# Turning and retention of the first mixer in one stage, and one comparison of four on GpSimd in wide tiles of attention

## The diff under test

- The input projection takes the gate columns (block 3) before the value columns (block 2), and GpSimd multiplies the gate by the norm's gain there; before, VectorE did it in the retention stage.
- `phase_even_turn` is folded into `phase_retention`: one block. Scores of the first chunk come right after the turned keys. The decay mask of chunk c + 2 is applied in step c. The transposes of attention's queries lie between the chunks, in their own banks. The products for the state of the last chunk, which nobody reads, are no longer made.
- The sums of squares are made by ScalarE from PSUM, four per chunk with an accumulator; mean, root, scaling and gate follow chunk by chunk, and the scaling and the gate are one operation per head.
- In attention tiles of 512 and 384 keys VectorE makes three of the four comparisons and GpSimd one; the narrower tiles keep two and two.

```diff
-EVEN_ORDER = (5, 0, 1, 4, 2, 3)
+EVEN_ORDER = (5, 0, 1, 4, 3, 2)
...
+                sp.dma_start(gain[:, :], g.dram["ret_norm_g"].rearrange("h d -> (h d)").partition_broadcast(P)).then_inc(s.gain, 16)
...
+                pool.wait_ge(s.gain, 16)
+                for t in range(NT):
+                    pool.wait_ge(s.ev, 4 * EVEN_ORDER.index(3) + t + 1)
+                    gate = proj[:, t, 1536:2048]
+                    pool.tensor_tensor(gate, gate, gain[:, :], ALU.mult).then_inc(s.gated, 1)
...
-def phase_even_turn(g, proj, m):
+def phase_retention(g, proj, m, yT):
...
+        y = sb("y", [P, NT, RH * P])
+        junk = sb("junk", [P, P])
+        ss = sb("ss", [P, NT, RH])
+        rs = sb("rs", [P, NT, RH])
+        head = lambda h: slice(h * P, (h + 1) * P)
+        row_bank = (4, 5, 0, 1)
...
+                    if t < NT - 1:
+                        pool.tensor_tensor(m.kz[:, t, :].rearrange("p (h d) -> p h d", d=RDK), k,
+                                           const(g, "zeta").unsqueeze(2).broadcast_to([P, RH, RDK]), ALU.mult).then_inc(s.kz, 1)
+                pool.wait_ge(s.load, 96)
+                pool.tensor_copy(m.pos_row[:, :], m.pos_row_i[:, :])
                 pool.tensor_copy(m.expand[:, :].rearrange("p (q h) -> p q h", h=AH),
-                                 ident.unsqueeze(2).broadcast_to([P, P, AH])).then_inc(s.kz, 1)
...
+                def scores(c):
+                    if c >= 2:
+                        pe.wait_ge(s.decayed, c - 1)
+                    for h in range(RH):
+                        if c == 0:
+                            pe.wait_ge(s.ev_q, h + 1)
+                            pe.wait_ge(s.ev_k, h + 1)
+                        mm = pe.matmul(bank(g, c % 2)[:, head(h)], m.kT[:, h, c * P:(c + 1) * P],
+                                       m.qT[:, h, c * P:(c + 1) * P], start=True, stop=True)
+                    mm.then_inc(s.inner, 1)
+                    if c < NT - 1:
+                        pe.wait_ge(s.kz, c + 1)
+                        if c >= 2:
+                            pe.wait_ge(s.state, RH * (c - 1))
+                        for h in range(RH):
+                            mm = pe.matmul(bank(g, 4 + c % 2)[:, head(h)], m.kz[:, c, head(h)],
+                                           proj[:, c, 1024 + h * P:1024 + (h + 1) * P], start=True, stop=True)
+                        mm.then_inc(s.u, 1)
+                def queries(r):
+                    if r == 0:
+                        pe.wait_ge(s.ev_k, RH)
+                    if r >= 2:
+                        pe.wait_ge(s.qa_even, r - 1)
+                        pe.wait_ge(s.qa_odd, r - 1)
+                    turn(6 + r % 2, [proj[:, t, QA + r * P:QA + (r + 1) * P] for t in range(NT)]).then_inc(s.qa, 1)
+                def rows(c):
+                    for h in range(RH):
+                        pe.wait_ge(s.yn, RH * c + h + 1)
+                        tr = pe.transpose(bank(g, row_bank[c])[:, head(h)], y[:, c, head(h)], ident)
+                    tr.then_inc(s.ytr, 1)
...
+                scores(0)
+                queries(0)
+                for c in range(NT):
+                    if c + 1 < NT:
+                        scores(c + 1)
+                    pe.wait_ge(s.decayed, c + 1)
+                    if c >= 2:
+                        pe.wait_ge(s.y_out, c - 1)
+                        pe.wait_ge(s.sq, RH * (c - 1))
+                    if c == 1:
+                        pe.wait_ge(s.qx, RH)
+                    if c:
+                        pe.wait_ge(s.state, RH * c)
+                    for h in range(RH):
+                        yb = bank(g, 2 + c % 2)[:, head(h)]
+                        mm = pe.matmul(yb, inner[:, c % 2, head(h)], proj[:, c, 1024 + h * P:1024 + (h + 1) * P],
+                                       start=True, stop=(c == 0))
+                        if c:
+                            mm = pe.matmul(yb, m.qxT[:, h, c * P:(c + 1) * P], state[:, h, :], start=False, stop=True)
+                    mm.then_inc(s.y, 1)
+                    if c + 1 < NT:
+                        queries(c + 1)
+                pe.wait_ge(s.qa_even, 3)
+                pe.wait_ge(s.qa_odd, 3)
+                turn(6, [proj[:, t, KA:VA] for t in range(NT)], DH).then_inc(s.ka, 1)
+                pe.wait_ge(s.qa_even, 4)
+                pe.wait_ge(s.qa_odd, 4)
+                pe.matmul(bank(g, 7)[:, 0:P], quadT[:, :], pos_quad[:, :], start=True, stop=True).then_inc(s.pos, 1)
+                for c in range(NT):
+                    rows(c)
...
+                def evict(c):
+                    act.wait_ge(s.y, c + 1)
+                    act.copy(y[:, c, :], bank(g, 2 + c % 2)).then_inc(s.y_out, 1)
+                    for h in range(RH):
+                        if c or h:
+                            act.wait_ge(s.sq, RH * c + h)
+                        act.activation(junk[:, :], bank(g, 2 + c % 2)[:, head(h)], ACT.Square,
+                                       accum_out=ss[:, c, h:h + 1]).then_inc(s.sq, 1)
+                def even(r):
+                    act.wait_ge(s.qa, r + 1)
+                    act.activation(m.qaT[:, :, 2 * r], bank(g, 6 + r % 2)[0:DH, :], ACT.Copy, scale=m.q_gain[0:DH, :]).then_inc(s.qa_even, 1)
+                def root(c):
+                    act.wait_ge(s.ms, c + 1)
+                    act.activation(rs[:, c, :], ss[:, c, :], ACT.Sqrt).then_inc(s.rstd, 1)
+                def turned(c):
+                    act.wait_ge(s.ytr, c + 1)
+                    act.copy(yT[:, 0:RH, c * P:(c + 1) * P], bank(g, row_bank[c]).rearrange("p (h n) -> p h n", h=RH)).then_inc(s.yT, 1)
...
+                even(0)
+                for c in range(NT):
+                    evict(c)
+                    if c + 1 < NT:
+                        even(c + 1)
+                    root(c)
+                for c in range(NT):
+                    turned(c)
...
+                def odd(r):
+                    dve.wait_ge(s.qa, r + 1)
+                    dve.tensor_scalar(m.qaT[:, :, 2 * r + 1], bank(g, 6 + r % 2)[DH:P, :], m.q_gain[DH:P, :], None,
+                                      ALU.mult).then_inc(s.qa_odd, 1)
+                def mean(c):
+                    dve.wait_ge(s.sq, RH * (c + 1))
+                    link(dve.tensor_scalar(ss[:, c, :], ss[:, c, :], 1.0 / P, EPS, ALU.mult, ALU.add))
+                    dve.reciprocal(ss[:, c, :], ss[:, c, :]).then_inc(s.ms, 1)
+                def gated(c):
+                    dve.wait_ge(s.rstd, c + 1)
+                    for h in range(RH):
+                        at = y[:, c, head(h)]
+                        dve.scalar_tensor_tensor(at, at, rs[:, c, h:h + 1], proj[:, c, 1536 + h * P:1536 + (h + 1) * P],
+                                                 ALU.mult, ALU.mult).then_inc(s.yn, 1)
...
+                dve.tensor_scalar(m.q_gain[:, :], q_gain[:, :], -DH ** -0.5, None, ALU.mult).then_inc(s.q_gain, 1)
+                def decay(c):
+                    dve.wait_ge(s.inner, c + 1)
+                    dve.tensor_tensor(inner[:, c % 2, :], bank(g, c % 2), const(g, "decayT"), ALU.mult).then_inc(s.decayed, 1)
+                decay(0)
...
                 for h in range(RH):
+                    dve.wait_ge(s.ev_q, h + 1)
+                    xi = const(g, "xi")[:, head(h)].unsqueeze(1).broadcast_to([P, NT, P])
                     dve.tensor_tensor(m.qxT[:, h, :].rearrange("p (t n) -> p t n", t=NT),
+                                      m.qT[:, h, :].rearrange("p (t n) -> p t n", t=NT), xi, ALU.mult).then_inc(s.qx, 1)
+                    if h == 0:
+                        decay(1)
+                for c in range(NT):
+                    if c < NT - 1:
+                        dve.wait_ge(s.u, c + 1)
+                        dve.wait_ge(s.y, c + 1)
+                        if c:
+                            dve.wait_ge(s.state, RH * c)
+                        for h in range(RH):
+                            u = bank(g, 4 + c % 2)[:, head(h)]
+                            if c == 0:
+                                dve.tensor_copy(state[:, h, :], u).then_inc(s.state, 1)
+                            else:
+                                dve.scalar_tensor_tensor(state[:, h, :], state[:, h, :], float(np.exp(log_g[h] * P)), u,
+                                                         ALU.mult, ALU.add).then_inc(s.state, 1)
+                    if c + 2 < NT:
+                        decay(c + 2)
+                    odd(c)
+                    mean(c)
+                    gated(c)
+                dve.wait_ge(s.ka, 1)
+                dve.tensor_scalar(m.kaT[:, :], bank(g, 6)[0:DH, :], m.k_gain[0:DH, :], None, ALU.mult)
+                dve.wait_ge(s.rep, 144)
...
-def phase_retention(g, proj, m, yT):
...
+    split = lambda i: 3 if tile(i) >= 16 else 2
...
-                    make_steps(pool, i, (2, 3), s.steps_p)
+                    make_steps(pool, i, range(split(i), 4), s.steps_p)
...
```

(78 more changed lines are left out.)

18 lines of the change are left out of this document (3 added, 15 removed).

## What the kernel has to compute

```python
def retention(q, k, v, pos):
    ...
    q = rotary(q, pos)
    k = rotary(k, pos) * dk ** -0.5
    log_g = jnp.log(1.0 - 2.0 ** (-5.0 - jnp.arange(H, dtype=jnp.float32)))
    ...
    inner = jnp.einsum('bcnhd,bcmhd->bhcnm', qc, kc) * d_intra[:, None]
    y_intra = jnp.einsum('bhcnm,bcmhe->bcnhe', inner, vc)
    u = jnp.einsum('bcmhd,hm,bcmhe->cbhde', kc, zeta, vc)

    def step(r, u_c):
        return r * chunk_decay[:, None, None] + u_c, r

    _, r_prev = lax.scan(step, jnp.zeros_like(u[0]), u)
    y_cross = jnp.einsum('bcnhd,hn,cbhde->bcnhe', qc, xi, r_prev)
    return (y_intra + y_cross).reshape(B_, T, H, dv)

def dsa_attention(q, k, v, qi, ki, wi, pos, rel_bias, q_gain, k_gain):
    ...
    q = rmsnorm(q, q_gain)
    k = rmsnorm(k, k_gain)
    ...
        _, sel = lax.top_k(score, topk)
        valid = sel <= tb[None, :, None]
        ...
        bias = rel_bias[t5_bucket(posb[:, :, None] - pos_sel)]
        logits = (jnp.einsum('bqhd,bqkd->bhqk', qb, k_sel).astype(jnp.float32) * dh ** -0.5
                  + jnp.moveaxis(bias, -1, 1).astype(jnp.float32))
        logits = jnp.where(valid[:, None], logits, -jnp.inf)
        p = jax.nn.softmax(logits, axis=-1).astype(v.dtype)
        return jnp.einsum('bhqk,bqkd->bqhd', p, v_sel)
    ...

def even_mixer(h, pos, rel_bias, w_in, ret_norm_g, dsa_q_g, dsa_k_g, w_out):
    B_, T, _ = h.shape
    qr, kr, vr, gr, qa, ka, va, qi, ki, wi = jnp.split(h @ w_in, EVEN_SPLITS, axis=-1)
    y_ret = retention(qr.reshape(B_, T, RET_HEADS, RET_DK), kr.reshape(B_, T, RET_HEADS, RET_DK),
                      vr.reshape(B_, T, RET_HEADS, RET_DV), pos)
    y_ret = rmsnorm(y_ret, ret_norm_g).reshape(B_, T, RET_HEADS * RET_DV) * jax.nn.silu(gr)
    y_att = dsa_attention(...)
    y = jnp.concatenate([y_ret.astype(h.dtype), y_att.reshape(B_, T, DSA_HEADS * DSA_DH).astype(h.dtype)], axis=-1)
    return y @ w_out
```

## Baseline

| | us |
|---|---|
| median of 3 runs | 2645.9 (2641.56 to 2646.16) |
| the profiled execution: its own time | 2649.24 |
| its span in the profile | 2647.4 |
| busy in the span: PE / DVE / ACT / POOL | 2391.5 / 1054.4 / 528.3 / 388.3 |

### Its profile

One profiled execution on the slowest core, in us unless ns is written; L12 is line 12 of the kernel. 1 busy time (PEld: TensorE's weight loads), 2 busy tenths in 40 slices (PEclk: granted clock), 3 DMA queues, 4 the chain that ended last, 5 costly groups with the idle time before them and its releaser, 6 DMA issues. The chain is left out here.

```text
span 2647.4 us, 26042 instructions
## 1 busy us (share of the span) xinstructions
PE 2391.5 (90%) x8852; PEld 1175.9 (44%) x8857; DVE 1054.4 (40%) x2131; ACT 528.3 (20%) x1440; POOL 388.3 (15%) x408
## 2 busy tenths in 40 slices
PE   6999699799999999975999998959799999989996
PEld 2433454454444444432444447844454444434442
DVE  2799662443333223225003324950353333222225
ACT  2113241211111111101002215930211111111110
POOL 0441370011111111100000001300001111111110
PEclk8999799889999999987999997979899999999998
DMA  6865201859989899977222202010568989989977
GB/s 245 324 238 191 80 1 46 328 219 401 379 344 404 343 381 415 408 295 265 91 69 79 71 11 80 1 69 27 224 245 348 381 338 399 382 326 417 410 318 307
DMA packets 167233, 655.23 MB, mean 247 GB/s; under 512 B 27146, under 2 KB 28330, under 8 KB 132798
## 3 DMA queue, kind: packets, MB, share of 16 engines
q1 hardware_dynamic: 105376, 460.59, 44.8%
q10 hardware_dynamic: 32640, 125.84, 12.1%
q0 software_dynamic: 29088, 67.16, 6.5%
HBM read 627.24 MB, written 65.06 MB: 261 GB/s over the span
## 5 line engine op out<-in xcount | busy, mean ns | idle before, releaser
L1496 PE MATMUL ps<-w_ffn,work_ffn 128*128 128x512 f32 (+1 forms) x2080 | 711.3, 610 | 19.3 <-issue 16.3
L1496 PEld LDWEIGHTS ps<-w_ffn,work_ffn 128*128 128x128 f32 (+1 forms) x2080 | 275.2, 168 | 386.7 <-issue 386.7
L1522 PE MATMUL ps<-ring,moe_ffn_hidT 128*128 128x512 f32 (+1 forms) x1040 | 362.1, 606 | 4.1 <-DVE moe_ffn_hidT L1817 2.2
L1811 DVE TENSOR_TENSOR moe_ffn_hid<-moe_ffn_hid,ps 128x256 f32<-128x256 f32 x98 | 41.3, 421 | 626.4 <-ACT moe_ffn_hid L1629 626.4
L1342 POOL DMA_INDIRECT parts_scratch<-work_ffn,moe_ffn_index_out x98 | 99.1, 1012 | 946.9 <-DVE work_ffn L1827 946.3
L1629 ACT ACTIVATE moe_ffn_hid<-ps 128x256 f32<-128x256 f32 x98 | 37.6, 384 | 962.0 <-PE ps L1496 962.0
L2041 PE MATMUL ps<-hT,ring 128*128 128x512 f32 x512 | 222.5, 592 | 0.0
L1827 DVE TENSOR_TENSOR work_ffn<-ps,gate_b 128x512 f32<-128x512 f32 x196 | 135.5, 692 | 177.4 <-PE ps L1522 177.4
L1522 PEld LDWEIGHTS ps<-ring,moe_ffn_hidT 128*128 128x128 f32 (+1 forms) x1040 | 132.1, 167 | 164.8 <-issue 161.3
L2112 DVE SCALAR_TENSOR_TENSOR ssd_in_conv<-ps,ssd_in_tapsT,ssd_in_conv 128x511 f32<-128x511 f32 (+2 forms) x96 | 71.9, 749 | 269.5 <-ACT ssd_in_conv L2078 267.2
L578 PE MATMUL ps<-ring,hT 128*128 128x512 f32 (+1 forms) x384 | 166.8, 586 | 2.0 <-PEq L285 2.0
(11 more groups left out here) (371 smaller groups left out, 2292.4 us busy)
## 6 DMA issues: line engine op xcount, KB each, us to landing
w_ffn<-exp_w_dram SPq DMA_DIRECT2D x260, 1024.0 KB, 14.2
ring<-exp_w_dram ACTq DMA_DIRECT2D x120, 1024.0 KB, 17.3
ada_piece<-ada_w_dram SPq DMA_DIRECT2D x40, 1024.0 KB, 5.3
w_ffn<-parts_scratch SPq DMA_DIRECT2D x16, 2048.0 KB, 10.7
ring<-ssm_w_in_dram SPq DMA_DIRECT2D x24, 1024.0 KB, 5.1
ring<-even_w_in_dram SPq DMA_DIRECT2D x10, 1024.0 KB, 8.5
ring<-exp_w_dram SPq DMA_DIRECT2D x10, 1024.0 KB, 11.9
ring<-ada_w_dram SPq DMA_DIRECT2D x8, 1024.0 KB, 12.4
```

Of the source, the lines that this page charges most:

```text
L1496: mm = pe.matmul(bank(g, 2 + n % 2)[k * part:(k + 1) * part, :].rearrange("p (w n) -> p w n", w=2), rowsT[:, n % 2, j, k * part:(k + 1) * ...
L1522: mm = pe.matmul(bank(g, 5 + half)[k * part:(k + 1) * part, :], hidT[:, n % 2, j * P + k * part:j * P + (k + 1) * part], slots[:, (u.w + k ...
```

## Forecast, written ahead of the run

No engine was full in turning and retention; after the change, transposes and small loads bound its start, then a ScalarE and VectorE chunk loop. Sum: 15 + 1.6 - 3, about 13.5 us saved, 2632.5 us, range 2626 to 2640.

## Timing with the edit

New time over old: 0.9945, so faster.

The changed kernel took 2630.68 us (median of 4 runs, 2629.28 to 2632.80) against 2646.03 us (2641.56 to 2648.53) for the kernel before: 15.35 us less, a ratio of 0.9945 with a 95% interval of 0.9927 to 0.9962. Its profiled execution took 2630.49 us, with a span of 2628.7 us.

The account below looks back on a forecast made before the run.

Parts of the forecast that it names:

- The early start of the scores: Merged stage start: first scores follow the keys, ending TensorE's 8.8 us idle while VectorE and ScalarE evict attention's queries.
- The chunk loop: Merged retention: each chunk costs ScalarE an estimated 4 us with waits, VectorE about as much; four chunks give 16 us.
- the whole stage: Turning and retention, 46.1 us before: attention starts near 300 us instead of 315.5 us, about 15 us saved.
- The first tile of attention: Start of attention: first tile waits for one GpSimd comparison instead of two (3.4 us), saving about 1.6 us.
- the third comparison: Attention's wide tiles: VectorE becomes the bound in up to thirteen of sixteen; 0.2 us net each, 3 us lost.
- The product of gate and gain on GpSimd: Input projection: the gate's product on GpSimd fits into that engine's idle time.

## Looking back

### Why the prediction was right, and where it missed

**The main cause.** The forecast was 2632.5 us and a saving of about 13.5 us; the kernel took 2630.68 us, 15.35 us less. The cause is the stage of turning and retention, which fell from 46.13 to 31.44 us, 14.69 us less. Inside it the first output product starts 10.55 us after the stage's start instead of 21.42 us, the end after the last chunk takes 6.78 instead of 12.34 us, and the chunk loop between them takes 1.74 us more.

**What in the stage makes it.** Two parts of the change carry it, each undone alone in the merged stage. With the product of gate and gain and the sums of squares given back to VectorE the stage took 39.88 us (8.44 us more). With the queries of attention turned ahead of the first scores it took 36.18 us (4.74 us more). A third is a condition: with the decay mask of a chunk behind the norm of the chunk before, instead of two chunks ahead, the stage took 43.65 us (12.21 us more, of which an estimated 3.9 us by a lower clock of TensorE). That is worse than its place in the kernel before, right behind the state update; this place was not tried in the merged stage, so 12.21 us is not what two chunks ahead are worth. These prices are not shares and need not add up to 14.69 us. The norm chunk by chunk matters little: with it behind the loop the stage took 32.24 us (0.80 us more). With queries first and norm last together it took 38.69 us; the 7.44 us from there to the kernel before (separate stages, VectorE's list ahead of the scores, squares and scaling at the end, the products for the last state) were not taken apart.

**The early start of the scores** was forecast: TensorE's idle 8.8 us ahead of them would go. It did, and the first scores start 5.62 instead of 18.20 us into the stage. The forecast put that idle time down to the evictions of attention's queries. They were only the first part of it, until 282.3 us: then VectorE alone worked for 4.9 us (keys of attention, scaled queries, small tables), until 287.26 us, and the scores followed at 287.57 us. Turning the queries of attention first delays the first output by 6.44 us; for the further 4.1 us to the kernel before, that list of VectorE's, which now stands beside and behind the chunks, is the explanation that the trace offers, not one that a run isolated.

**The chunk loop** was put at 4 us a chunk, with ScalarE and VectorE about equally loaded. VectorE's period is 4.5 us, and VectorE alone bounds the loop: it is busy 12.93 of 14.10 us, ScalarE 9.59 us. With the product and the squares given back to VectorE the period became 6.56 us. The squares on ScalarE start 0.40 us apart, as estimated. The period was forecast low and the load shared, but the whole stage came out near: forecast about 15 us shorter, it was 14.69 us shorter.

**The first tile of attention** was forecast to gain 1.6 us, since GpSimd makes one comparison of about 1.7 us ahead of it and not two. It gained 1.50 us (4.08 instead of 5.58 us from the first comparison to the first maximum), and with two comparisons on each engine the 5.58 us came back. The wait for GpSimd is gone whole: TensorE comes to the comparisons 2.50 us into attention (305.81 us) without waiting, where it had waited 2.93 us.

**The step that failed** is the cost of the third comparison in the other wide tiles: "0.2 us net for each, 3 us". It cost nothing. The period of a tile 512 keys wide is 3.76 us in all three of the kernel before, the changed one and the changed one with two comparisons on each engine, and from the sixth tile's maximum to the last each of the three takes 64.52 us. The forecast took VectorE's comparison at the 0.61 us that it takes with GpSimd at work beside it (1.22 us for two), and allowed only a small relief. GpSimd's one comparison (324.40 to 325.96 us in one tile) is done before VectorE begins its scaling and comparisons at 326.07 us: three comparisons take 1.27 us, 0.42 us each, and the scaling of the probabilities 0.48 us instead of 0.83 us. VectorE then waits 0.35 us for TensorE, so TensorE sets the period and VectorE has room. The Trainium skill, "SBUF — State Buffer", section "Who interferes with whom", counts `tensor_scalar` among the operations that can enter the modes in which VectorE contends with GpSimd for a shared pair of ports, and `tensor_reduce` not. The traces agree on which operations suffer: comparisons 0.42 against 0.61 us and scaling 0.48 against 0.83 us, while a reduction over 512 columns took 0.69 us both beside a comparison of GpSimd in attention and in the chunk loop of the kernel before, where GpSimd is silent. The same section says that the loser "fully blocks"; here VectorE's scaling and its first comparison ran from 336.21 to about 337.6 us, inside one operation of GpSimd (336.07 to 337.89 us, the second of its pair), slowed by about half and not held back until that one was over, and with two comparisons on each engine GpSimd made 18 of them in 30.20 us without a gap while VectorE scaled and compared in every tile. The measurement decides.

**The rest.** 14.69 us of the stage and 1.50 us of the first tile make 16.2 us, 0.8 us more than the medians show; that is less than the spread of either kernel's runs. The forecast of 13.5 us held a charge of 3 us that did not come; without it the sum would have been 16.6 us, no farther from the measured 15.35 us. The median could not have told the two apart, and that it lay near the forecast says nothing for the charge. The product of gate and gain on GpSimd was expected to fit into the input projection. It ran from 258.34 to 264.27 us, and GpSimd was then idle for 7.39 us. The stage did start 2.50 us later in the changed kernel's profile, but 2.2 us of that are there before the projection's first matmul, which leaves 0.3 us at most; that the product costs nothing was not tested by itself.

### What to carry to other kernels

When two stages with a light and a heavy engine are merged, count the work of the engine that will fill the merged loop: here the gain of 14.69 us needed both the order (scores early, the mask not behind the norm) and 2.03 us a chunk taken from VectorE; that work given back took back more than half of the gain, late scores a third. An operation's time in a trace holds the contention of its moment: before pricing one more of it, look at what its neighbour does then and what it will do after the change. A mask or copy that stands between two products of TensorE belongs in front of what VectorE can do meanwhile; behind it, the stage was 12.21 us longer, part of it because TensorE's clock fell.

### What the runs showed of the hardware

- VectorE's comparison of 128x512 f32 into bf16 took 0.61 us beside a running comparison on GpSimd and 0.42 us with GpSimd silent; where the two engines' comparisons ran together longest, at the start of attention, two of GpSimd took 3.79 us. GpSimd pays too: in a pair (334.53 to 337.89 us of the kernel before) the second comparison, beside VectorE's scaling and comparisons, took 1.82 us, and the first 1.54 us; a single one in the changed kernel, before VectorE scales, took 1.56 us.
- The first wide tiles of attention run long at the lower of TensorE's two levels, 1.2 and 2.4 GHz, although TensorE is full there. In the changed kernel the granted clock was 0.50 from 303.30 to 317.00 us, with TensorE busy all of it, and 1.00 from 318.30 us on; four turns of probabilities take 1.11 us in the first stretch and 0.66 us in the second. With the norm behind the loop, where the same program of attention follows, it was 0.50 from 302.20 to 311.00 us and 1.00 from 312.30 us on. In the kernel before it was 1.00 for the first 1.10 us of attention, and 0.50 from 319.50 to 331.00 us, after TensorE had waited 2.93 us for GpSimd. How many tiles run at the lower level thus differs from one profile to another: from the first maximum to the sixth it was 20.71 us in the changed kernel, 18.56 us with the norm behind the loop, and 20.91 us in the kernel before. What sets this is open. It is as large as some of the effects looked for, and one reason why the stage's length tells more than the median. The Trainium skill, "TensorE: Matmul & The Clock Gate", section "Part 1: The HAM clock gate", calls the throttled state the default and says that activity releases it; the traces agree in that the level rose while TensorE had long been full.
- A granted clock can fall inside a loop in which TensorE waits: with the mask in its own step TensorE waited 2.58, 2.74 and 4.48 us for it, and from the middle of the second chunk's products on a pair took 0.63 us instead of 0.39 us. In the changed kernel's loop TensorE waited 2.07 us once, ahead of the last chunk's products, and its pairs still took 0.39 us.
